# Narrow expert jobs: the first layer with the rows stationary and the weights moving

## The diff under test

In narrow jobs the first layer now has the rows as the stationary operand and the weights as the moving one, 512 columns at a time, and its sums for all 2048 columns lie in four banks with rows on partitions. Six of the eight depths (128 rows of the weights each) are split into high and low parts in 12 pieces, as the second layer's weights are in 8; the depths 6 and 7 are taken unsplit, in float32. The bias comes in as a product of a one-hot matrix with the rounded and remaining parts of all experts' biases. The activations, now with rows on partitions, are turned on TensorE before the second layer. A narrow job's weights are loaded by depth (1 MB, 8 KB to a partition), each depth of the next job as soon as this job's row has been split; the second layer's by pairs of depths. In wide jobs the products stay, and a chunk's load begins when the chunk is split rather than when its product is done.

```diff
+UNSPLIT = (6, 7)
+SPLIT = tuple(k for k in range(KT) if k not in UNSPLIT)
+LAST = len(SPLIT) - 2
+PIECES = (tuple((k, half) for k in SPLIT[:LAST] for half in range(2)) + tuple((k, 0) for k in SPLIT[LAST:])
+          + tuple((k, 1) for k in SPLIT[LAST:]))
...
+def load_depth(g, io, eng, expert, k):
+
+    src = io.w1.rearrange("e (k p) n -> p e k n", p=P)
+    eng.dma_start(raw_weights(g)[0][:, k, :].unsqueeze(1), src[:, bass.ds(expert, 1), k, :]).then_inc(g.w1_in[k].sem, 16)
+
+
+def load_second(g, io, eng, expert, m):
+
+    src = io.w2.rearrange("e (k p) n -> p e k n", p=P)
+    eng.dma_start(raw_weights(g)[1][:, 2 * m:2 * m + 2, :].unsqueeze(1), src[:, bass.ds(expert, 1), 2 * m:2 * m + 2, :]).then_inc(g.w2_in[m].sem, 16)
...
+    part_of = lambda i: slots[i % 4].rearrange("p (y s n) -> p y s n", y=2, s=2)
+    glu_t, sig_t, lin_t = (at(g, EG + n * HALF, HALF) for n in range(3))
+    act_rows = at(g, ACT_T, D_EXP)
+    x_high, x_low = (g.parts[0][:, (4 + n) * D:(5 + n) * D].rearrange("p (k t) -> p k t", k=KT) for n in range(2))
+    x_raw = g.x_raw[:, :].rearrange("p (k t) -> p k t", k=len(UNSPLIT))
+    b1_raw = at(g, YG, 2 * D_EXP)[0:EXPERTS]
+
+    def turned_row(k, after_wide):
+        if after_wide:
+            return bank(g, 4 + k // 2)[:, (k % 2) * JOB:(k % 2) * JOB + P]
+        return bank(g, k // 2)[:, (k % 2) * P:(k % 2 + 1) * P]
+
+    def raw_columns(k, half):
+        return raw1[:, k, :].rearrange("p (s h n) -> p s h n", s=2, h=2)[:, :, half, :]
+
+    def raw_of(i):
+        if i < FIRSTS:
+            return raw_columns(*PIECES[i])
+        return raw2[:, i - FIRSTS, :].rearrange("p (c n) -> p c n", c=2)
...
                     expert = sp.value_load(g.job_expert[0:1, bass.ds(n, 1)], min_val=0, max_val=EXPERTS - 1)
-                    for c in range(6):
-
-                        if c < 4:
-                            sp.wait_ge(made, 8 * n + (2 * c - 6))
-                        else:
-                            sp.wait_ge(w_lo_ready, 8 * n + (4 * c - 20))
-                        load_weights(g, io, sp, expert, c)
+                    count = sp.value_load(g.job_count[0:1, bass.ds(n, 1)], min_val=0, max_val=SEQ)
+                    with sp.If(count > P):
+                        for c in range(4):
+                            sp.wait_ge(v_lo_ready.sem, W1_PIECES * n + (v_lo_ready.count - W1_PIECES + 4 * c + 4))
+                            load_chunk(g, io, sp, expert, c)
+                    with sp.Else():
+                        for k in SPLIT:
+                            sp.wait_ge(v_lo_ready.sem, W1_PIECES * n + (v_lo_ready.count - FIRSTS + PIECES.index((k, 1)) + 1))
+                            load_depth(g, io, sp, expert, k)
+                        sp.wait_ge(x_turned, 4 * n + 1)
+                        for k in UNSPLIT:
+                            load_depth(g, io, sp, expert, k)
+                    for m in range(FT // 2):
+                        sp.wait_ge(w_lo_ready, 8 * n + (m - 3))
+                        load_second(g, io, sp, expert, m)
...
-            def first_narrow(n, c, s):
-                for a in range(2):
-                    for k in range(KT):
-                        last = nc.tensor.matmul(bank(g, 2 * (c % 2) + s)[:, a * JOB:a * JOB + P], w1[c][:, s, k, a * P:(a + 1) * P],
-                                                xt[:, k, 0:P], start=(k == 0), stop=(k == KT - 1))
-                last.then_inc(made, 1)
...
+            def narrow_job(n):
+                pe.wait_ge(rows_made.sem, rows_made.count + 3)
+                pe.wait_ge(xt_dve, 3 * n + 3)
+                pe.wait_ge(xt_act, 4 * n + 4)
+
+                def three(sums, high, low, part, first, final):
+                    nc.tensor.matmul(sums, high, part[:, 0], start=first, stop=False)
+                    nc.tensor.matmul(sums, low, part[:, 0], start=False, stop=False)
+                    return nc.tensor.matmul(sums, high, part[:, 1], start=False, stop=final)
+
+                def bias():
+                    for b in range(4):
+                        bank_free(n, b)
+                        cols = slice((b % 2) * D_EXP + (b // 2) * HALF, (b % 2) * D_EXP + (b // 2 + 1) * HALF)
+                        nc.tensor.matmul(bank(g, b), g.choice[:, :], g.b1_rows[:, cols], start=True, stop=False)
+
+                def first_layer(i):
+                    k, half = PIECES[i]
+                    pe.wait_ge(v_lo_ready.sem, W1_PIECES * n + (v_lo_ready.count + W1_PIECES - FIRSTS + i + 1))
+                    for s in range(2):
+                        last = three(bank(g, 2 * half + s), x_high[:, k, :], x_low[:, k, :], part_of(i)[:, :, s, :], False, False)
+                    last.then_inc(slot_used.sem, 1)
+
+                def native(k, half):
+                    if half == 0:
+                        pe.wait_ge(g.w1_in[k].sem, 16 * n + (g.w1_in[k].count + 16))
+                    for s in range(2):
+                        last = nc.tensor.matmul(bank(g, 2 * half + s), x_raw[:, UNSPLIT.index(k), :], raw_columns(k, half)[:, s, :],
+                                                start=False, stop=(k == UNSPLIT[-1]))
+                        if k == UNSPLIT[-1]:
+                            last.then_inc(made, 2)
+
+                def turn_act(half):
+                    pe.wait_ge(act_ready, 4 * n + 2 * half + 2)
+                    for t in range(4):
+                        last = nc.tensor.transpose(bank(g, 6 + half)[:, t * P:(t + 1) * P], act_rows[:, (4 * half + t) * P:(4 * half + t + 1) * P], g.ident[:, :])
+                    last.then_inc(act_turned.sem, 1)
+
+                def turn_rows():
+                    pe.wait_ge(gathered, 32 * n + 64)
+                    for k in range(KT):
+                        last = nc.tensor.transpose(bank(g, k // 2)[:, (k % 2) * P:(k % 2 + 1) * P], xg[:, 0, k * P:(k + 1) * P], g.ident[:, :])
+                        if k % 2 == 1:
+                            last.then_inc(x_turned, 1)
+
+                def second_layer(f):
+                    i = FIRSTS + f
+                    if f % 4 == 0:
+                        pe.wait_ge(act_lo_ready, 4 * n + f // 2 + 2)
+                    pe.wait_ge(w_lo_ready, 8 * n + f + 1)
+                    for c in range(2):
+                        last = three(bank(g, 4 + c), act_hi[:, f, 0:P], act_lo[:, f, 0:P], part_of(i)[:, :, c, :], f == 0, f == FT - 1)
+                        if f == FT - 1:
+                            last.then_inc(y_made, 2)
+                    if i < USES:
+                        last.then_inc(slot_used.sem, 1)
+                    elif i < PARTS - 1:
+                        last.then_inc(piece_used, 1)
+
+                bias()
+                for i in range(FIRSTS - 2):
+                    first_layer(i)
+                for k in UNSPLIT:
+                    native(k, 0)
+                for i in range(FIRSTS - 2, FIRSTS):
+                    first_layer(i)
+                native(UNSPLIT[0], 1)
+                turn_act(0)
+                native(UNSPLIT[1], 1)
+                for f in range(3):
+                    second_layer(f)
+                turn_act(1)
+                second_layer(3)
+                turn_rows()
+                for f in range(4, FT):
+                    second_layer(f)
...
+            def piece_high(n, i):
+                if i < FIRSTS and PIECES[i][1] == 0:
+                    landed = g.w1_in[PIECES[i][0]]
+                    act.wait_ge(landed.sem, 16 * n + (landed.count + 16))
+                elif i >= FIRSTS and i % 2 == 0:
+                    landed = g.w2_in[(i - FIRSTS) // 2]
+                    act.wait_ge(landed.sem, 16 * n + (landed.count + 16))
+                if i >= 4:
+                    part_free(act, n, i - 4)
+                nc.scalar.activation(part_of(i)[:, 0], raw_of(i), ACT.Copy).then_inc(v_hi_ready.sem if i < FIRSTS else w_hi_ready, 1)
...
+            def narrow_job(n):
+
+                def gate(half):
+                    act.wait_ge(g_ready, 8 * n + 4 * half + 4)
+                    nc.scalar.activation(sig_t, glu_t, ACT.Silu, scale=ALPHA).then_inc(s_ready, 2)
+
+                def act_high(half):
+                    act.wait_ge(act_turned.sem, 2 * n + (act_turned.count + half + 1))
+                    nc.scalar.activation(act_hi[:, 4 * half:4 * half + 4, 0:P], bank(g, 6 + half).rearrange("p (f t) -> p f t", f=4),
+                                         ACT.Copy).then_inc(act_hi_ready, 2)
+
+                for i in range(3, 12):
+                    piece_high(n, i)
+                gate(0)
+                act.sem_inc(low_out.sem, 9)
+                for i in range(12, 14):
+                    piece_high(n, i)
+                act_high(0)
+                for i in range(14, 16):
+                    piece_high(n, i)
+                gate(1)
+                for i in range(16, 18):
+                    piece_high(n, i)
+                act_high(1)
+                for i in range(18, PARTS):
```

(189 more changed lines are left out.)

323 lines of the change are left out of this document (124 added, 199 removed).

## The program it belongs to

```python
def clamped_swiglu(hcat):
    glu, lin = hcat[..., :D_EXPERT], hcat[..., D_EXPERT:]
    glu = jnp.minimum(glu, SWIGLU_LIMIT)
    lin = jnp.clip(lin, -SWIGLU_LIMIT, SWIGLU_LIMIT)
    return glu * jax.nn.sigmoid(SWIGLU_ALPHA * glu) * (lin + 1.0)
...
    def expert_block(args):            # D_MODEL = D_EXPERT = 1024, float32
        xb, e = args
        act = clamped_swiglu(xb @ w1[e] + b1[e])     # w1[e]: 1024 x 2048
        return act @ w2[e] + b2[e]                   # w2[e]: 1024 x 1024
```

## Where the time went without the edit

| | |
|---|---|
| time, median of 3 runs (lowest, highest) | 2713.43 us (2707.74, 2713.51) |
| profiled execution: time, span | 2711.94 us, 2709.9 us |
| granted TensorE clock over the span | 0.977 |
| busy share of the span: PE, VectorE, ScalarE | 95%, 56%, 42% |
| first layer of the narrow jobs, PE (L2164) | 603.6 us, 5376 records |
| second layer of all jobs, PE (L2225) | 479.5 us, 2064 records |
| share of the chain that ended last: L2164, L2225 | 21%, 17% |
| bytes moved | 527.44 MB |

### One profiled run, no edit

How to read it: one execution, slowest core, us unless ns; L and a number is a source line. 1 busy time by engine, 2 the same in 40 slices (tenths; PEclk the granted TensorE clock), 3 DMA queues, 4 the chain that set the end, 5 groups by cost and what they waited for, 6 DMA issues and landing times.

```text
span 2709.9 us, 44426 instructions
## 1 busy us (share of the span) xinstructions
PE 2577.0 (95%) x15134; PEld 2169.7 (80%) x15135; DVE 1522.6 (56%) x2673; ACT 1145.9 (42%) x1865; POOL 313.2 (12%) x327
## 2 busy tenths in 40 slices
PE   7999989988999997999999999999999999999994
PEld 4366655557888785888888999999999999999994
DVE  5655536775222456767676888874444445445444
ACT  2244324544111334555555666663333333333333
POOL 1000000000000125111111111112112111211211
PEclk9999989999999997999999999999999999999997
DMA  5000010002111475966666888889999999999994
GB/s 147 5 6 6 16 33 16 1 1 71 50 48 43 169 145 126 313 215 217 213 214 214 253 261 253 266 253 307 349 344 337 341 347 334 345 345 335 343 346 157
DMA packets 424966, 527.44 MB, mean 195 GB/s; under 512 B 28116, under 2 KB 334808, under 8 KB 424856
## 3 DMA queue, kind: packets, MB, share of 16 engines
q1 hardware_dynamic: 403816, 464.31, 53.1%
q0 software_dynamic: 20032, 62.11, 9.8%
q10 hardware_dynamic: 1040, 0.00, 0.0%
HBM read 482.23 MB, written 44.14 MB: 194 GB/s over the span
## 4 chain that ended last, share of the span: by engine, by line
PE 58%; DMA 1%; issue 0%; DVE 0%; ACT 0%; POOLq 0%; SPq 0%; POOL 0%; DVEq 0%; ACTq 0%
PE banks L2164 21%; PE banks L2225 17%; PE banks L2176 12%; PE banks L2177 7%; PE banks L2148 1%; DMA acc_rows<-arena,rows 1%; DMA arena<-acc_rows 0%; DMA arena<-h_rows,rows 0%; DVE parts L2432 0%; DVE parts L2415 0%; SPq L2083 0%; DVE arena L2573 0%; POOLq L2109 0%; ACT arena L2404 0%; ACT parts L2306 0%
## 5 line engine op out<-in xcount | busy, mean ns | idle before, releaser
L2164 PEld LDWEIGHTS banks<-arena,arena 128*128 128x128 f32 x5376 | 603.5, 192 | 1.6
L2164 PE MATMUL banks<-arena,arena 128*128 128x128 f32 x5376 | 603.6, 275 | 0.0
L2176 PE MATMUL banks<-parts 128*128 128x512 f32 (+1 forms) x1536 | 497.8, 369 | 7.5 <-issue 7.5
L2225 PE MATMUL banks<-parts 128*128 128x512 f32 x2064 | 479.5, 391 | 0.0
L2225 PEld LDWEIGHTS banks<-parts 128*128 128x128 f32 x2064 | 384.2, 188 | 78.6
L2177 PE MATMUL banks<-parts 128*128 128x256 f32 x1536 | 430.7, 280 | 0.0
L2428 DVE TENSOR_TENSOR parts<-arena,parts 128x1024 fp32r<-128x1024 f32 x264 | 314.5, 1222 | 64.5 <-ACT parts L2299 64.5
L2176 PEld LDWEIGHTS banks<-parts 128*128 128x128 f32 x1536 | 289.1, 188 | 43.7 <-issue 7.9
L2432 DVE TENSOR_TENSOR parts<-arena,parts 128x1024 fp32r<-128x1024 f32 x192 | 233.6, 1222 | 104.2 <-ACT parts L2306 102.2
L2177 PEld LDWEIGHTS banks<-parts 128*128 128x128 f32 x1536 | 290.2, 189 | 0.4
L2461 DVE TENSOR_SCALAR arena<-banks,arena 128x128 f32<-128x128 f32 x336 | 102.0, 345 | 333.9 <-PE banks L2164 330.3
(11 more groups left out here) (336 smaller groups left out, 3392.9 us busy)
## 6 DMA issues: line engine op xcount, KB each, us to landing
arena<-in_w SPq DMA_DIRECT2D x264, 1024.0 KB, 7.8
arena<-in_w SPq DMA_DIRECT2D x66, 2048.0 KB, 12.9
arena<-in_x SPq DMA_DIRECT2D x16, 512.0 KB, 9.2
merge_raw<-in_w_in SPq DMA_DIRECT2D x32, 256.0 KB, 2.9
arena<-in_w_in SPq DMA_DIRECT2D x11, 512.0 KB, 5.7
h_rows<-arena POOLq DMA_DIRECT2D x10, 512.0 KB, 8.5
acc_rows<-arena SPq DMA_DIRECT2D x8, 512.0 KB, 5.8
arena<-acc_rows SPq DMA_DIRECT2D x8, 512.0 KB, 7.6
```

The source lines that it names most:

```text
L2164: last = nc.tensor.matmul(bank(g, 2 * (c % 2) + s)[:, a * JOB:a * JOB + P], w1[c][:, s, k, a * P:(a + 1) * P], xt[:, k, 0:P], start=(k == ...
L2176: nc.tensor.matmul(sums[:, :, 0:rows], first_part[p][:, 0, k, :], x_both[:, :, k, 0:rows], start=(k == 0), stop=(k == KT - 1))
L2225: last = nc.tensor.matmul(bank(g, 2 * c + h), x[:, f, h * P:(h + 1) * P], second_part(q, wide)[:, y, a, :], start=(f == 0 and x is act_hi ...
```

## Measured

The edit cost 10.4% of the run time.

The changed kernel took 2996.06 us (median of 4 runs, 2991.05 to 2997.79) against 2713.39 us before (median of 4 runs too, where the table above has three): 1.1044 times as long, 95% interval 1.1025 to 1.1064. That is 283 us more, where a small gain was forecast.

A forecast was written before the change was run, and what follows sets the result against it. TensorE was taken to bound narrow jobs: 37.2 us of work plus 3 us of hand-over waits, with transfers leaving little below 38; 38.5 to 41.5 us a job, likeliest 39.8. Forecast 2701 us, range 2660 to 2738.

The forecast's parts named there:

- a small gain: Whole kernel: 2701 us forecast, 2660 to 2738; chance 0.49 of faster by over 0.2%, 0.16 within.
- The sum of TensorE's work: TensorE, one narrow job: products 17.4 and 7.1, transposes 1.7, second layer 11.0; 37.2 us, 3.2 less than before.
- the hand-overs: Narrow jobs: TensorE waits on chains of limit, table load, gate, splits on ScalarE and VectorE, product; 3 us idle.
- the first turning of the activations: Narrow job, before the first transposes of activations: TensorE idle about 0.8 us.
- the second: Narrow job, before the second turning of the activations: TensorE idle 1.0 us.
- the fifth second-layer row: Narrow job, ahead of this row in the second layer: TensorE idle 0.9 us.
- the job's start: Start of a narrow job: TensorE idle 0.3 us.
- VectorE's operations: Narrow job: 20 subtractions, 24.4 us, and about 9 us of other pieces; 33 us of 37, in fixed order.
- Wide jobs keep their products: Wide jobs: products unchanged; the change acts on the 21 narrow jobs.
- The way named for a slower end: Narrow jobs: hand-overs over 4 us, VectorE late all through; 41.4 us a job, 2735 in all; slower's chance 0.35.
- the transfers: Narrow jobs: 12.6 MB of weights need 33 us at 386 GB/s, some 38 with gathers and scatters.

## Review

### Why the prediction was wrong

**The main cause of the measured outcome** is that VectorE waits at every job for its own program, because of where its loop over the jobs came to lie. With nothing changed but the slot where that loop begins, at the start of a block of 256 instructions, the changed kernel took 2716.37 us instead of 2996; with the loop begun at slot 239, so that the same instructions end in a third block, 2980.73. The queue that carries instructions moved 195 packets in the changed kernel, 33 with the loop at the start of a block and 196 at slot 239. VectorE's pause between its last operation of one narrow job and its first of the next was 12.26 us, and 2.35 with the loop well placed. The Trainium skill, page "Runtime: NRT & Kernel Launch", section "Instruction fetch mechanics", has most engines hold two such blocks. That the changed kernel's loop lay in three blocks itself is inferred from the likeness to slot 239. Whether the 25 instructions that were added to the loop or the 8 ahead of it pushed it there is not shown.

**The sum of TensorE's work, 37.2 us a narrow job instead of 40.35, held.** With the loop well placed TensorE's job of 40.57 us holds about 3.3 us of waiting, so some 37.2 of work. Split products follow each other at 0.23 us as forecast.

**The waits of TensorE for chains through VectorE and ScalarE, the hand-overs, were forecast to cost 3.0 us of that gain. They cost about 3.3, but elsewhere.** Read from the starts of TensorE's records with the loop well placed, 0.5 us were lost ahead of the first turning of the activations (forecast 0.8), 0.35 ahead of the second (1.0), 0.55 ahead of the fifth second-layer row (0.9), and 1.9 at the job's start (0.3): there four bias products of 0.23 us took 2.84, because the third and fourth wait until ScalarE and VectorE have scaled the rows of the job before. That the total came so near is luck: three of the four terms were too large and one far too small. The forecast's own terms add up to 37.2 + 3.0 = 40.2 us; it took 39.8 as likeliest and gave no reason for the difference. So with the program in place the new order is level with the old one, 40.57 us against 40.35, and the small gain would not have come even then.

**The step that failed is the turn from job to job.** The prediction summed VectorE's operations, 33 us of 37, and at the job's start let TensorE wait 0.3 us; it gave VectorE's way around its loop no time. In the changed kernel that way took 12.26 us. TensorE stood for 9.2 us of it on average (194.0 us in 21 waits), and the clock, at 1.2 instead of 2.4 GHz after that idle time, took about 1.6 more. From 40.57 to 52.1 us are 11.5 a job, 242 us over 21 jobs; the last 0.7 of the 11.5 is not taken apart.

**"Wide jobs keep their products" was right, but not that they keep their time.** The first narrow job began at 1866.3 us in the changed kernel, at 1827.7 with its loop well placed, and at about 1826.9 before: 39 us were lost ahead of the narrow jobs by the same pause.

**The way named for a slower end, hand-overs above 4 us with VectorE late all through (2735 us), was not what happened.** VectorE is late once a job, at one place. Nor did the transfers bind, which the forecast took to run near their limit at 386 GB/s: in the changed kernel they moved 408 GB/s in the 2 us in which the gap began, and neither TensorE nor ScalarE waited for a DMA in the narrow jobs. Their part is that they stretch VectorE's wait behind the branch that picks the kind of job: it was 5.57 us, and 2.98 with the narrow jobs' weight loads left out.

**The same pause is dearer in the new order.** In the kernel before, VectorE waited 8.2 us for TensorE's first result at the turn of the loop anyway:

```profile
2073.62 0.61 DVE L2461 TENSOR_SCALAR arena<-banks,arena 128x128 f32<-128x128 f32 x2 [8.23 <-PE banks L2164]
```

With its loop pushed into three blocks that kernel lost 108 us. In the new order TensorE has 4.1 us of split products (18 of 0.23) when the bias is done and then needs VectorE's next piece, and the lost time is 264 us between the two placements. The longer code and the missing slack came with the same change.

### What to carry to other kernels

When a change lengthens an engine's loop body, compare the packets of the instruction queue before and after: they went from 32 to 195 here, and this small row named the cause. Idle time that ends with "issue" between a loop's last and first instruction, on an engine that others wait for, is a suspect for such a fetch; placing the loop in fewer blocks is a change of one argument. TensorE's loop over the jobs carries another, `hint_back_edge=True`, in both kernels; whether it would have spared VectorE the wait was not tried. And price the turn of the loop for every engine that feeds the critical one early in an iteration, not only its operations.

### What was not expected of the hardware

VectorE's wait for its program behind a branch took 2.98 us where only gathers and scatters moved data and 5.57 where weights moved too, at 268 to 385 GB/s in windows of 2 us: here it lengthened with the data transfers beside it. And the same loop made the kernel 264 us slower or faster by the slot where its first instruction lies.
